# Eight-core DeepNorm hybrid decoder: retention's PSUM banks and orders, four down pairs, bf16 copies of every weight, a bf16 load of x, and a shorter preamble

## The edit

Parts, all in one: (1) retention frees the bank of each half of q or k by itself, puts some first and last products in other banks, and does the group norm of unit 6 inside unit 7; (2) the mixers' down projections rotate over four pairs of banks instead of two; (3) bf16 copies are kept of the mixers' weights too (stored in tile 0), while those of SwiGLU's "cv" and "d" blocks are stored in tile 1 instead of tile 0, and tile 1 reads these as f32 again; "d" loads are interleaved with the last "w" loads in tiles 0 and 1; (4) x of tiles 1 to 3 is loaded a second time, by one DMA that turns it into bf16, for the transposes of the tile's first stage; (5) the gating constants are set up inside the first gating mixer, not ahead of stage 0, and the first weight loads wait for x and for its transposes.

```diff
@@ load_keys
-    return [(s, "cv", i) for i in range(2)] + [(s, "w", i) for i in range(NW)] + [(s, "d", i) for i in range(6)]
+    cv, w, d = ([(s, what, i) for i in range(m)] for what, m in (("cv", 2), ("w", NW), ("d", 6)))
+    if s >= 12:
+        return cv + w + d
+    return cv + w[:6] + [d[0], w[6], d[1], w[7], d[2], w[8]] + d[3:]
@@ stored
-        return key[0] < 6 and key[1] in ("cv", "w", "d") and key[0] % 6 in SI_F
+        return 6 <= key[0] < 12 if key[1] in ("cv", "d") else key[0] < 6
@@ tensor_program, pe_mixer_a
-        self.pe_setup_a(e, w)
+            if s == 1 and c in (3, 5):
+                self.pe_setup_a(e, w, (c - 3) // 2)
-        self.pe_down(e, w, s, [(s, "ao", j) for j in range(4)], 16, range(NC), (4, 6))
+        self.pe_down(e, w, s, [(s, "ao", j) for j in range(4)], 16, range(NC), DOWN_PAIR)
@@ pe_proj, pe_mixer_b
-            b = self.next_bank(w, ("qk", s, u, step), ("rot", (s, u, part)))
+            b = self.next_bank(w, ("qk", s, u, step), ("rotb%d" % hf, (s, u, part)))
-            b = self.next_bank(w, ("v", s, u, c), ("vv", (s, u, c)))
+            b = self.next_bank(w, ("v", s, u, c), ("vv", (s, u, c)), (6, 7, 4, 5)[c] if u == 0 else None)
-                b = self.next_bank(w, ("gt", s, u, c), ("silu_g", (s, u, c)))
+                b = self.next_bank(w, ("gt", s, u, c), ("silu_g", (s, u, c)), (0, 2, 3, 2)[c] if u == 7 else None)
-                    self.pe_down(e, w, s, [(s, "bo", j) for j in range(4)], 16, [c - 1], (0, 2))
-        self.pe_down(e, w, s, [(s, "bo", j) for j in range(4)], 16, [3], (0, 2))
-        self.pe_down(e, w, s, [(s, "bo", j) for j in range(4)], 16, range(4, NC), (4, 6))
+                    self.pe_down(e, w, s, [(s, "bo", j) for j in range(4)], 16, [c - 1], (0,))
+        self.pe_down(e, w, s, [(s, "bo", j) for j in range(4)], 16, [3], (2,))
+        self.pe_down(e, w, s, [(s, "bo", j) for j in range(4)], 16, range(4, NC), DOWN_PAIR)
@@ act_mixer_b, dve_mixer_b
+                if (u, c) == (7, 0):
+                    self.act_group_norm(e, w, s, 6)
...
-                elif c >= 1:
-                    self.act_cast(e, w, s + 1, c - 1)
-            if u < 7:
+            if u < 6:
                 self.act_group_norm(e, w, s, u)
@@ dve_proj, step < 4: each half multiplied as it comes, its bank freed at "rotb"
+            e.tensor_tensor(xc, bk, cs, ALU.mult).then_inc(*n.tick("vstep"))
+            e.tensor_tensor(xs, bk, sn, ALU.mult).then_inc(*n.up("rotb%d" % hf, (s, u, part)))
@@ weight_parts
+        if s >= 6 and what in ("av", "au", "ao", "bqk", "bv", "bg", "bo"):
+            return [(self.m_copy[self.m_slot(key)].rearrange("p (a b) -> p a b", b=1024), 4, 1024)]
@@ gpsimd_program
+            if key in ((0, "cv", 1), (0, "w", 0), (0, "w", 1)):
+                kind, c = (("xld3", 3), ("xT3", 3), ("xT7", 7))[key[2] + (key[1] == "w")]
+                w.wait_ge(*n.at(kind, (0, c)))
+            if key[0] % 6 == 0 and key[0] > 0 and key[0] // 6 not in x16:
+                if any(event[0] in ("p3", "wfree") and event >= ("p3", (key[0] - 1, KF - 1)) for event in over):
+                    x16.append(key[0] // 6)
+                    w.wait_ge(*n.at("p3", (key[0] - 1, KF - 1)))
+                    e.dma_start(out=self.bf(O_S, KD * T).rearrange("p (c d) -> p c d", d=D),
+                                in_=self.x[key[0] // 6 * T:(key[0] // 6 + 1) * T, :].rearrange("(c p) d -> p c d", p=128)
+                                ).then_inc(*n.up("x16", key[0] // 6, 16))
@@ sp_down
+        if s % 6 == 5 and s + 1 < NS:
+            for c in range(NC):
+                self.sp_x16_T(e, w, s + 1, c)
@@ sp_mixer_b
+            if s < 6 and u % 2 == 0:
+                self.sp_store(e, w, (s, "bg", u // 2))
+            if s < 6 and u % 2 == 1:
+                self.sp_store(e, w, (s, "bqk", (u + 1) // 2))
+                self.sp_store(e, w, (s, "bv", (u + 1) // 2))
```

More of the change, by code:

```diff
@@ L145, in __init__ @@
         self.next = 0
+        self.freed = {}
         self.after_mixer = None
@@ L175, in release @@
     def release(self, key, over):
+        self.freed.setdefault(over, []).append(key)
         m = self.size(key)
@@ L473, in pe_down @@
                 lhs = self.pe_lhs_down(w, s, f, c)
-                if c == NC - 1 and f == 0 and self.stored(key):
+                if c == NC - 1 and f == 0 and nf == KF:
                     for k in load_keys(s):
-                        w.wait_ge(*n.at(self.st(k), k))
+                        if self.stored(k):
+                            w.wait_ge(*n.at(self.st(k), k))
                 last = f == nf - 1
@@ L483, in pe_down, with pe_setup_a @@
                     ins.then_inc(*n.up("wfree", (s, key[2])))
-    def pe_setup_a(self, e, w):
+    def pe_setup_a(self, e, w, step):
         n = self.n
[L487 to L500, removed]
+        if step == 0:
+            w.wait_ge(*n.at("ac0", 0))
+            w.wait_ge(*n.at("pool", "ident"))
+            for half in range(2):
+                self.pe_open(w, 4 + half, ("vconst", ("set_w", half)))
+                for q in range(4):
+                    g = half * 4 + q
+                    ins = e.transpose(self.bank(4 + half, q * 128, (q + 1) * 128),
+                                      self.f32(O_WIN, 1024)[:, g * 128:(g + 1) * 128], self.f32(O_IDENT, 128))
+                ins.then_inc(*n.up("set_t", half))
+        else:
+            w.wait_ge(*n.at("pool", "ones"))
+            for half in range(2):
+                self.pe_open(w, 4 + half, ("vconst", ("set_b", 15)))
+                e.matmul(self.bank(4 + half), self.f32(O_ONES, 128), self.f32(O_WT, 1024)[:, half * 512:(half + 1) * 512],
+                         start=True, stop=True).then_inc(*n.up("set_s", half))
     def pe_mixer_a(self, e, w, s):
@@ L540, in pe_mixer_a, with next_bank @@
                     ins.then_inc(*n.up("am", (s, fc, g)))
-        self.pe_down(e, w, s, [(s, "ao", j) for j in range(4)], 16, range(NC), (4, 6))
-    def next_bank(self, w, what, over):
-        b = self.turn % 4
-        self.turn += 1
+        self.pe_down(e, w, s, [(s, "ao", j) for j in range(4)], 16, range(NC), DOWN_PAIR)
+    def next_bank(self, w, what, over, b=None):
+        if b is None:
+            b = self.turn % 4
+            self.turn += 1
         self.bank_of[what] = b
@@ L775, in act_mixer_a @@
                 self.act_late_casts(e, w, s)
+            if s == 1 and c == 5:
+                w.wait_ge(*n.at("vconst", ("set_w", 1)))
+                e.activation(self.bf(O_WST, 1024), self.f32(O_WT, 1024), AF.Copy).then_inc(*n.up("aconst", "wsT"))
         i = 0
@@ L947, in dve_setup_a @@
         m3 = self.f32(O_MASK, 128).unsqueeze(1).broadcast_to([128, 4, 128])
[L948 to L953, removed]
+        if step == 0:
+            w.wait_ge(*n.at("pool", "mask"))
+            for half in range(2):
+                w.wait_ge(*n.at("set_t", half))
+                e.tensor_tensor(wT[:, half * 512:(half + 1) * 512].rearrange("p (g t) -> p g t", t=128),
+                                self.bank(4 + half).rearrange("p (g t) -> p g t", t=128), m3,
+                                ALU.mult).then_inc(*n.up("vconst", ("set_w", half)))
+            return
         w.wait_ge(*n.at("ac1", 0))
@@ L958, in dve_setup_a @@
             w.wait_ge(*n.at("set_s", g // 4))
-            e.scalar_tensor_tensor(self.f32(O_ABIAS + fc * 512, 128), self.bank(6 + g // 4, (g % 4) * 128, (g % 4 + 1) * 128),
+            e.scalar_tensor_tensor(self.f32(O_ABIAS + fc * 512, 128), self.bank(4 + g // 4, (g % 4) * 128, (g % 4 + 1) * 128),
                                    self.f32(O_BCOL + 4 * fc, 1), bs[:, g * 128:(g + 1) * 128], ALU.mult,
-                                   ALU.add).then_inc(*n.up("set_b", fc))
+                                   ALU.add).then_inc(*n.up("vconst", ("set_b", fc)))
     def dve_rotary_table(self, e, w, k):
@@ L1007, in dve_rotary_next @@
         if ti == 1:
[L1008 to L1012, removed]
+            w.wait_ge(*n.at("aconst", "sin"))
+            w.wait_ge(*n.at("aconst", "cos"))
+            e.tensor_copy(S, self.f32(O_RT[0] + 4 * T, 1)).then_inc(*n.up("vconst", ("turn", ti, 4)))
+            e.tensor_copy(C, self.f32(O_RT[2] + 4 * T, 1)).then_inc(*n.up("vconst", ("turn", ti, 5)))
+            w.wait_ge(*n.at("vconst", ("turn", ti, 5)))
         else:
-            w.wait_ge(*n.at("turn", (ti - 1, 3)))
+            w.wait_ge(*n.at("vconst", ("turn", ti - 1, 3)))
         if ti >= 2:
@@ L1037, in dve_tsum @@
         w.wait_ge(*n.at("xT%d" % (p + 4), (s, p + 4)))
+        if s % 6 == 0 and s > 0:
+            for c in range(NC):
+                w.wait_ge(*n.at("xT%d" % c, (s, c)))
         if s % 6 == 5 and s < 18:
@@ L1133, in dve_mixer_a @@
             e.tensor_scalar(self.vln(c), vt, nm, r, ALU.add, ALU.mult).then_inc(*n.up("vln", (s, c)))
+            if s == 1 and c in (3, 5):
+                self.dve_setup_a(e, w, (c - 3) // 2)
         i = 0
@@ L1162, in dve_proj @@
```

(67 more changed lines are left out.)

164 lines of the change are left out of this document (83 added, 81 removed).

## The computation

```python
D_MODEL, BATCH, SEQ, DEPTH, CHUNK, D_FF = 1024, 8, 4096, 2, 128, 2816

def swiglu(x, w_gate, w_up, w_down):
    return (jax.nn.silu(x @ w_gate) * (x @ w_up)) @ w_down

def retention(x, w_in, w_out):
    q, k, v, g = split(x @ w_in)                  # 4 heads; q, k of 256, v, g of 512 each
    q, k = rotary(q), rotary(k) * 256 ** -0.5
    # per chunk: y = (q k^T * decay) v + (q S) * query_decay;  S = S * chunk_decay + (k * key_decay)^T v
    y = group_norm(y)
    return (jax.nn.silu(g) * y) @ w_out

def reference(x, ...):
    for i in range(DEPTH):
        x = layer_norm(ALPHA * x + 0.5 * swiglu(x, ...[i, 0]), ...)
        h = (chunked_spatial_gating if i == 0 else retention)(x, ...)
        x = layer_norm(ALPHA * x + h, ...)
        x = layer_norm(ALPHA * x + 0.5 * swiglu(x, ...[i, 1]), ...)
```

## Where the time went without the edit

| what | value |
| --- | --- |
| times of two runs | 5832.0 and 6216.86 us |
| profiled execution, time | 5852.16 us |
| its span, slowest core (4) | 5850.4 us; other cores 5762.2 to 5819.9 us |
| granted clock, median of each die | 0.963 and 0.957 |
| TensorE matmuls busy | 5292.7 us (90%), so 557.7 us idle |
| VectorE, ScalarE busy | 3358.3 us (57%), 1817.6 us (31%) |
| DMA of tile 0 (0:1600), share of the 16 engines by slices of 50 us | 0.27 to 1.23, 0.9 or more in 13 of 32 |
| TensorE idle, waiting for the mixers' weights (a_w_in, b_w_in) | 31.0 + 7.3 + 7.6 + 5.5 + 4.6 us |
| TensorE idle in the preamble (L492, L498) | 19.6 + 30.5 us |

### One profiled run, no edit

How to read it: one execution, slowest core, us unless ns; L and a number is a source line. 1 busy time by engine, 2 the same in 40 slices (tenths; PEclk the granted TensorE clock), 3 DMA queues, 4 the chain that set the end, 5 groups by cost and what they waited for, 6 DMA issues and landing times.

```text
span 5850.4 us, 76357 instructions; the slowest of 8 cores (5762.2 to 5850.4 us)
## 1 busy us (share of the span) xinstructions
PE 5292.7 (90%) x23846; PEld 2369.8 (41%) x24332; DVE 3358.3 (57%) x6433; ACT 1817.6 (31%) x3158; POOL 314.2 (5%) x454
## 2 busy tenths in 40 slices
PE   5899798888889999998999989999899998999899
PEld 2344343333334444443444434444344443444333
DVE  4556465556545746656555555566555574556655
ACT  2232222342233242243413422424233223233331
POOL 1000010001000000000000000000000000000000
PEclk9999999999999999999999999999999999999987
DMA  9955968858844443564444543476444445358441
GB/s 195 190 95 112 206 141 179 129 95 169 206 162 90 101 152 111 151 111 102 157 146 126 99 91 117 156 138 105 131 155 158 90 89 126 117 153 120 88 146 69
DMA packets 602936, 771.53 MB, mean 132 GB/s; under 512 B 322864, under 2 KB 512304, under 8 KB 569776
## 3 DMA queue, kind: packets, MB, share of 16 engines
q0 software_dynamic: 249280, 479.23, 36.8%
q1 hardware_dynamic: 353264, 287.39, 19.5%
HBM read 736.12 MB, written 141.56 MB: 150 GB/s over the span
## 4 chain that ended last, share of the span: by engine, by line
PE 68%; DVE 12%; DMA 12%; issue 5%; ACT 1%; SPq 1%; DVEq 1%; POOL 0%; another core or an unknown queue 0%; ACTq 0%; POOLq 0%
PE ps L406 26%; PE ps L479 11%; PE ps L478 10%; PE ps L530 4%; PE ps L515 3%; DMA arena<-arena 3%; PE ps L592 3%; PE ps L422 3%; DMA arena<-ffn_w_down 3%; PE ps L428 3%; DMA arena<-ffn_w_up 2%; PE ps L619 2%; PE ps L581 1%; DVE arena L916 1%; DVE arena L925 1%
## 5 line engine op out<-in xcount | busy, mean ns | idle before, releaser
L406 PE MATMUL ps<-arena 128*128 128x512 bf16 x7904 | 1780.4, 384 | 59.9 <-DVE arena L1061 24.6
L478 PE MATMUL ps<-arena 128*128 128x512 bf16 x3693 | 1432.2, 388 | 129.3 <-DMA arena<-ffn_w_down 82.3
L479 PE MATMUL ps<-arena 128*128 128x512 bf16 x3831 | 1485.0, 388 | 8.7 <-issue 0.9
L406 PEld LDWEIGHTS ps<-arena 128*128 128x128 bf16 x8064 | 792.1, 99 | 1041.3 <-issue 161.0
L695 ACT ACTIVATE arena<-arena 128x1024 bf16<-128x1024 f32 x192 | 202.1, 1055 | 1614.8 <-DVE arena L937 1217.9
L478 PEld LDWEIGHTS ps<-arena 128*128 128x128 bf16 x3840 | 382.1, 100 | 616.0 <-issue 198.4
L479 PEld LDWEIGHTS ps<-arena 128*128 128x128 bf16 x3840 | 381.8, 99 | 469.3 <-issue 51.0
L916 DVE SCALAR_TENSOR_TENSOR arena<-arena,ps 128x1024 f32<-128x1024 f32 x192 | 234.1, 1219 | 439.6 <-PE ps L479 433.3
L1093 DVE TENSOR_TENSOR arena<-arena,ps 128x512 f32<-128x512 f32 x288 | 197.8, 687 | 493.2 <-ACT arena L742 493.2
L422 PE MATMUL ps<-arena 128*128 128x512 bf16 x1004 | 263.7, 407 | 140.8 <-DMA arena<-arena 80.5
L1109 DVE TENSOR_TENSOR arena<-arena,ps 128x512 f32<-128x512 f32 x288 | 198.1, 688 | 311.0 <-PE ps L406 309.6
(11 more groups left out here) (133 smaller groups left out, 4866.0 us busy)
## 6 DMA issues: line engine op xcount, KB each, us to landing
arena<-w_copy POOLq DMA_DIRECT2D x108, 1792.0 KB, 8.2
w_copy<-arena SPq DMA_DIRECT2D x36, 1792.0 KB, 12.8
arena<-d_copy POOLq DMA_DIRECT2D x60, 1024.0 KB, 6.3
arena<-a_w_in POOLq DMA_DIRECT2D x32, 1024.0 KB, 15.2
arena<-b_w_in POOLq DMA_DIRECT2D x32, 1024.0 KB, 9.8
arena<-cv_copy POOLq DMA_DIRECT2D x24, 1024.0 KB, 5.8
arena<-ffn_w_gate POOLq DMA_DIRECT2D x44, 512.0 KB, 10.8
arena<-ffn_w_up POOLq DMA_DIRECT2D x44, 512.0 KB, 17.0
```

The lines of the kernel that those rows point to most:

```text
L406: ins = e.matmul(self.bank(b), wt[:, k, :], mv, start=k == 0 and j in (1, 2, 5), stop=k == 3 and j in (2, 3, 4), skip_group_check=True)
L478: e.matmul(self.bank(b0), lhs, wt[:, fi, 0:512], start=f == 0, stop=last)
L479: ins = e.matmul(self.bank(b0 + 1), lhs, wt[:, fi, 512:1024], start=f == 0, stop=last)
```

## Forecast, written ahead of the run

The prediction took TensorE to set the time, busy 5292.7 of 5850.4 us, leaving mainly idle time to win. Its terms summed to -220, from 5832 to about 5615 us, 8 times in 10 between 5520 and 5720.

## Timing with the edit

Run time went down by 3.7%.

| | before | changed |
| --- | --- | --- |
| ratio of times, 95% interval | 1 | 0.9627 [0.9535, 0.9719]: faster |
| times that are compared | 5824.44 to 5878.69 us | 5600.45, 5606.76, 5677.79 us |
| median of all executions | 5946.89 us of 10 | 6276.64 us of 12 |
| profiled execution, span of its slowest core | 5850.4 us (core 4) | 5676.2 us (core 1) |
| TensorE busy in that span | 5292.7 us | 5365.7 us (95%) |

The median of all executions is the larger one because in 9 of the 12 one die or both ran at a mean granted clock of 0.81 to 0.93, against 0.95 to 0.97 otherwise, and only executions without such a die give the times that are compared. A thirteenth execution, which is not in these rows, took 5618.17 us.

What follows compares the result with a forecast made beforehand.

Steps and rivals of the forecast that it cites:

- Retention: Of TensorE's 32.1 us wait for the group norm's output and 31.2 us for rotary's banks, plus smaller ones, about half goes: -40 us.
- Tile 0's down projections: In tile 0, the 82.3 us wait for w_down shrinks as four SwiGLU stages each shed about 7.7 MB of stores: -50 us.
- The four pairs: Mixers' last chunks: the 59.4 us wait for the last residual sum's bank goes, part returning as transpose waits: -40 us.
- Tile starts: At three tile starts, the wait for transposes at SwiGLU's start (80.5 us in 10 times overall) goes: -40 us.
- Launch: First SwiGLU product starts at about 30 us instead of 60.26, without the preamble and with x ahead of weights: -30 us.
- Mixer weights: In tiles 1 to 3 the mixer weights are read at half the bytes: -25 us of 56.
- what the copies give back: SwiGLU weights read as f32 again and stored in tile 1, mixer stores in tile 0: +30 us.
- Clock: A higher granted clock behind fewer TensorE gaps, from 0.83 or 0.86 around a gap, elsewhere mostly 1.00: -25 us.
- The strongest way to the other side: Mixers' 28 stores and tile 1's doubled traffic delay pages in 12 stages, about 25 us each: about 5960 us; slower 0.03.

## Review

### Why the prediction was right or wrong

The forecast was 5615 us, between 5520 and 5720. The executions that are compared took 5600.45 to 5677.79 us, a ratio of 0.9627 to the kernel before, and there the forecast held. The median of all 12 executions, 6276.64 us, lies far outside the range. The step that failed there is the clock: the forecast took it, away from gaps, as mostly 1.00 and started from 5832 us, the time of one execution of which that was true. In 9 of 12 executions of the changed kernel a die or both had a mean of 0.81 to 0.93, and 5 of 10 of the kernel before took 6015 us or more. Over all runs on record 32 of 46 executions of the changed kernel and its variants were of this kind, and 10 of 24 of the kernel before. Whether a kernel whose TensorE is busy 95% of the time instead of 90% meets that clock more often was not tested.

**Main cause.** TensorE waits less: it stood idle for 464 to 511 us of the kernel before and for 293 to 359 us of the changed one (on the cores whose trace has every product), and the largest part of this is retention. With retention's program alone put back, the median span of the dies whose mean clock was over 0.955 went from 5589.1 to 5684.8 us, 96 us of a gain of 203 to 218, and a retention stage took 303 to 321 us instead of 268 to 287. The rest, each put back alone: the second bf16 load of x +50 us; the copies +24 us; the four pairs of banks 0 us; the load order -36 us, a loss. These sum to 134 us; the launch, read from the traces, is about 20 us more (the first gating mixer started at 314 to 324 us before, and at 290 to 309 us in the kernels that share the changed launch). Some 50 to 60 us stay open. One part may be that single removals leave out what parts do for each other. Another may be the chips: the kernel before takes 5792.3 us on one and 5807.4 us on the other, and copies, pairs and load order were undone on the first, so that each of these three may be worth up to 15 us more than it reads. That is an estimate from these two medians, and neither part has been split off.

**Retention, forecast -40 us: the mechanism was right, the size missed by more than half.** I took "about half" of two waits, 63 us together, one of which I called that for the group norm's output (its line is the SiLU of the gates, which holds a bank that the down projection needs), and put the smaller ones beside them at very little. The smaller ones are the wait of v's products for rotary's banks and that of the product with the state for VectorE's new state; in the trace of before:

```profile
PE ps L592 <- DVE arena L1185: 17.3, 7, 5.6
PE ps L634 <- DVE arena L1234: 14.8, 9, 3.6
```

All four were 95 us there. With the old program back in the changed kernel they are 39.2 + 35.1 + 19.9 + 14.8 = 109 us: nearly all of them went, not half. What took their place is small, up to 10.1 us in all for rotary ahead of the scores, and the transposes of the next SwiGLU (8 to 10 us a stage).

**Tile 0's down projections, forecast -50 us: wrong.** The waits for w_down did go, from 82.3 to 2.1 us. The step that failed is that I counted only the stores that left tile 0's SwiGLU stages (about 31 MB) as a gain and entered the mixers' new stores (28 copies of 1 MB) as a small loss elsewhere. Tile 0 moves about the same bytes as before (157 GB/s over 1561 us on core 0, 159 GB/s over 1572 us on core 7), and loads run ahead through the ring from one stage into the next, so its queues stay as full (a DMA share of 0.77 before, 0.82 after). Where the old copies alone were put back, tile 0's four SwiGLU stages took 1056 to 1072 us together, against 1061 to 1079 us on the same chip with the new ones. And the new load order made it worse: with w blocks delayed by d blocks VectorE waited 106.2 us for ffn_w_up in tile 0 instead of 35.1, and TensorE's products waited for VectorE, 74.2 us over the span instead of 19.9. With the old order alone put back VectorE waited 31.2 us, tile 0 took 1511 to 1525 us instead of 1538 to 1588, and the kernel gained 36 us. I read the interleaving as harmless because the trace of before showed waits for w_down and few for w; I did not ask what the w blocks, now later, would be waited for by.

**The four pairs, forecast -40 us: wrong.** I saw that part would return as a wait for transposes and said so; nearly all of it returned. With two pairs put back the bank wait was 60.9 us and the transpose wait 44.9 instead of 99.6, and the span did not change (5588.6 against 5589.1 us; 3 to 4 us in a tile where tiles are compared). The product behind the bank needs the transposes of the same chunks whose residual sums free the bank.

**Tile starts, forecast -40 us: right** (with the second load of x left out the kernel was 50 us longer: the gaps, and a clock of 0.86 instead of 1.00 behind them). **Launch, forecast -30: nearly.** The first product is 35 us earlier, the first gating mixer only about 20. The difference is lost behind the first product, in waits for VectorE's weight sums and additions: 19.0 and 20.2 us in the first stage of core 3, where core 0 of before had 12.7 and 3.6. **Mixer weights and what the copies give back, forecast -25 and +30:** +5 in sum, a small loss, and -24 measured, since the kernel was 24 us longer with the old copies put back. Gain and cost read apart, the copies gave about 44 us in tiles 1 to 3 and cost some 20 us in tile 0. **Clock, forecast -25: too small,** where it can be seen apart. TensorE was busy for 5275 to 5289 us before and for 5226 to 5251 us in the changed kernel with two pairs put back, whose span is the same (cores whose trace has every product and never a clock of 0.81). The time at the half clock, 1.2 GHz, fell from 392 to 446 us to 279 to 337 us. This is part of the sizes above, not a term beside them.

The errors cancelled, which is luck: retention gave 56 us more than I said, the copies 29 and the tile starts 10 more. Against that, tile 0's SwiGLU stages gave nothing of their 50 us and the load order took 36 more, the pairs gave next to nothing of their 40, the launch 10 less, and the 25 for the clock is no term of its own. The 50 to 60 us that no single part shows fill up the rest. The strongest way to the other side, 12 stages with late pages at 25 us each, did not come about, and its 5960 us do not follow from its own numbers: 300 us on top of 5612 are 5912.

### What to carry to other kernels

Before you enter a wait as a gain, look at what stands in line behind it: a PSUM bank freed by the last residual sum is worth next to nothing where the next product also needs that chunk's transpose, while banks held by a pair of operations inside a stage, with the engine idle at most 1.8 us at a time, were worth nearly all that the list of waits said (34.7 us of waits came back with rotary's banks, and 30 us of time). When stores move between stages that share one prefetch ring, sum the bytes of the whole tile, not of the stage. And when a load order is changed, ask which in-order engine will wait for the load that is now later, and who waits for that engine.

### What the runs showed of the hardware that I had not expected

The clock of 0.81 came and went under the same load. It stood at 0.81 in windows of the first 1130 us on core 1 of the changed kernel in which TensorE was busy for all of their 50 us, and at 1.00 in a window just as busy between them and at 0.99 or 1.00 in all such windows after 1200 us:

```profile
100.00:150.00 50.00, 50.00 (x192) 20.76 (x191) 30.00 (x46) 21.11 (x35) 6.02 (x7) 0.81 0.77 158
...
500.00:550.00 50.00, 50.00 (x192) 20.70 (x191) 37.86 (x83) 5.29 (x5) 0.00 (x0) 0.81 0.19 34
...
800.00:850.00 50.00, 50.00 (x233) 22.50 (x230) 33.33 (x72) 7.34 (x9) 3.50 (x4) 1.00 0.56 68
...
1050.00:1100.00 50.00, 50.00 (x192) 20.67 (x190) 28.26 (x58) 5.29 (x5) 0.00 (x0) 0.81 0.22 63
```

In the same 50 us it issued 192 products at the one and 233 at the other, so the clock shows in full in the work done.

It also went by pairs of neighbouring cores, not by dies. Core 3, on the same die as core 1, was at 1.00 where core 1 was at 0.81, and at 0.81 where core 1 was at 1.00 (core 3 at 100 and 5200 us, then core 1 at 5200 us):

```profile
100.00:150.00 50.00, 49.88 (x230) 22.04 (x229) 36.20 (x57) 24.31 (x41) 7.30 (x9) 1.00 1.04 226
5200.00:5300.00 100.00, 100.00 (x401) 42.35 (x399) 56.81 (x116) 42.61 (x92) 3.16 (x6) 0.81 0.31 88
```

```profile
5200.00:5300.00 100.00, 99.98 (x488) 45.99 (x486) 65.86 (x130) 50.47 (x108) 3.70 (x7) 1.00 0.35 102
```

In every trace that shows it, the two cores of a pair had it at nearly the same times. With the load of x as bf16 left out, cores 0 and 1 had it within 30 to 3639 us and cores 2 and 3 within 2668 to 6153 us; with retention's old program, cores 4 and 5 within 30 to 3020 us and cores 6 and 7 from 3245 us on. In the kernel before, cores 6 and 7 had it within 63 to 388 us and cores 4 and 5 from 5638 us on. What sets it off was not tested.
